# Forgetting attention: the decay row added by a second matrix product instead of by broadcast rows from DRAM, with the query blocks in ascending order

## The chip, the cores and the metric

The kernel runs on one core of a Trainium2 chip. The metric is the device time of one execution in microseconds (us). All times below are of that core.

## The reference, cut to what matters

The program is one forward pass of four layers over 512 positions of width 1024. The change is in the second layer, the odd one, and there in its attention of 12 heads of 128 dimensions:

```
def forgetting_attention(q, k, v, f_logit, f_bias, q_g, k_g):
    q = rms_norm(q.reshape(bsz, seq, C_HEADS, C_DIM), q_g)...
    k = rms_norm(k.reshape(bsz, seq, C_HEADS, C_DIM), k_g)...
    log_f = jax.nn.log_sigmoid(f_logit + f_bias)
    cum = jnp.cumsum(log_f, axis=1).transpose(0, 2, 1)
    def block(start, qb, cqb):
        causal = q_pos[:, None] >= k_pos[None, :]
        s = einsum('bhqd,bhkd->bhqk', qb, k) * scale
        s = s + (cqb[..., :, None] - cum[:, :, None, :])
        p = softmax(where(causal, s, -inf))
        return einsum('bhqk,bhkd->bhqd', p, v)
```

The term `cqb` is the same for a whole row of the scores and drops out of the softmax. What is left to add to the scores is one row of 512 numbers for each head, minus `cum` of that head, the same row for every query. `odd_layer` projects the normalised input to q, k, v, gates and so on, runs this attention and a cross attention over 256 memory positions, multiplies by silu gates and projects back.

## The kernel before, in words

**Large products.** A weight matrix is streamed in units of up to 4 x 128 rows by 512 columns. Each unit is loaded to `raw` (two buffers), ScalarE makes `w_hi` of it (L1019, 2048 columns at once), VectorE makes `w_lo` = raw - w_hi in four pieces (L1431), and TensorE multiplies high and low parts in three products of each tile (`three`, L1787 to L1789) into PSUM `G`. A chunk of 512 output columns takes two units. A unit has four slots m = 0 to 3 on TensorE, each of 12 products of 512 columns. ScalarE may start `w_hi` of unit n + 2 only when unit n is finished on TensorE, and VectorE starts its slot work of a new unit with a piece of `w_lo` that needs this `w_hi`. All engines run their instructions in the order written.

**Attention hosted in the slots.** The 12 heads are worked in three groups of four. A group's attention is "hosted" by the chunks that follow: at the start of each slot of the large product every engine first does one attention slot t. Slot 0 of a group lies in the second slot of the silu chunk, slots 3, 7, 11 and 15 open a unit (t = 3 and 11 the second unit of a chunk, 7 and 15 a new chunk or, in the last group, the output projection). In slot t:

- TensorE (`pe_slot`): in every fourth slot the product of the probabilities and v of a finished head (L1831, four block rows of 512, 384, 256 and 128 columns); then the transposes of step t - 2's probabilities (L1843, one for each 128 keys); then step t's scores, query block i of a head against the keys 0 to 128(i + 1) (L1854), into a bank of PSUM `X`.
- VectorE (`dve_slot`): adds the row and takes the maximum of the scores (L1493, out to `att`), negates it (L1497, "score"), and then divides step t - 1's exponentials by their sum (L1505, L1512, "p_ready").
- ScalarE (`act_slot`): copies step t - 2's transposed probabilities (L1058) and takes the exponential of step t (L1076).

A head has four steps, one for each block of 128 queries. Before, this attention (kind "C") takes them in descending order, i = 3, 2, 1, 0; the other kinds ascend.

**The decay row before.** In the stage "forget" VectorE scans the sums of all 12 heads into `cum` (12 partitions x 512, L1722). SyncE's queue stores them to DRAM (L756), waits, and loads heads 0 to 2 back, each broadcast over 128 partitions, to one of three buffers `c_row` (L759). The rows of the nine later heads are loaded from ScalarE's queue, each when the last step of the head three before it has its exponentials (L1081). GpSimd masks the row's 128-column diagonal block of each step in place (L940, affine_select), which is possible because the steps descend: a block once masked is not read by a later step other than as masked or left out. VectorE waits for "row_masked" and reads the row as the second operand of L1493. GpSimd also does the squares of the q and k chunks (L983), in one queue with the masks.

Of the kernel before, what the change touches and what calls it, by code (L numbers as in the profile page):

```python
# [5 lines left out]
F32 = mybir.dt.float32  # L6
F32R = mybir.dt.float32r
I32 = mybir.dt.int32
ALU = mybir.AluOpType
# [118 lines left out]
def build(nc, w, out, upto=None):  # L128
# [3 lines left out]
    with ExitStack() as ctx:  # L132
# [3 lines left out]
        def sem(name):  # L136
            return ctx.enter_context(nc.semaphore(name))
# [84 lines left out]
        cum = big[0:C_HEADS, 20, :]  # L222
        c_row = [att[:, 17, :], att[:, 19, :], big[:, 21, :]]
        dC = nc.dram_tensor("forget_sums", (C_HEADS, SEQ), F32).ap()

# [123 lines left out]
        def is_last(s, t):  # L349

            return 0 <= t < len(s.steps) and t % TT == TT - 1

        def attention(kind, heads, y0, gate):


            s = Stage("attend", akind=kind, heads=heads, y0=y0, aux={}, operand=state["operand"], gate=gate)
            s.i = ("attention", kind, len(plan))
            s.n = state["n"]
            s.steps = [(hd, TT - 1 - i if kind == "C" else i) for hd in range(heads) for i in range(TT)]
            s.slots = len(s.steps) + (5 if kind == "A" else 3)  # L360
            return s

        def plan_slot(s, t):
            if not 0 <= t < s.slots:
                return
            if s.akind == "prep":
                return plan_prep_slot(s, t)
            if s.akind == "s5":
                return plan_s5_slot(s, t)
            use, kind, T = s.aux, s.akind, len(s.steps)  # L370
            if kind == "A" and is_last(s, t - 5):
                use["ot", s.steps[t - 5][0]] = aux("y", s.i, s.steps[t - 5][0])
            if is_last(s, t - 3):
                hd = s.steps[t - 3][0]
                if kind == "A":
                    use["pv", hd] = aux("on_ready", s.i, hd)
                    mark("o_squared", s.i, hd)
                    mark("on_ready", s.i, hd)
                else:
                    use["pv", hd] = aux("y", s.i, hd)  # L380
                    mark("y", s.i, hd)
            if kind == "A" and is_last(s, t - 5):
                mark("y", s.i, s.steps[t - 5][0])
            if 0 <= t - 2 < T:
                use["pt", t - 2] = aux("pt_copied", s.i, t - 2)
                mark("pt_copied", s.i, t - 2)
            if t < T:
                for m in range(2 if kind == "A" else 1):
                    use["qk", t, m] = aux(*(("exp_done", s.i, t) if kind == "X" else ("score", s.i, t)))
                mark("score", s.i, t)  # L390
                mark("exp_done", s.i, t)
                mark("p_ready", s.i, t)
                if kind == "C":
                    mark("row_masked", s.i, t)
            if t == s.slots - 1:
                state["y"] = ("y", s.i, s.heads - 1)
# [71 lines left out]

        c_mix = []

        def plan_odd():
# [3 lines left out]
            plan_owed_stage(owed)  # L475
            s = stage("forget", kt_ready=state["kt_ready"], n=state["n"])
            mark("wc_split", 0)
            s.aux = aux("f_logit", s.i)
            for name in ("f_one", "f_logit", "f_log", "log_f", "cum_done"):
                mark(name, s.i)  # L480
            state["forget"] = s
            plan_chunks([("qk", "N", dict(name="oxq", dst=8, hd=128)), ("silu", "T", dict(dst=12))])
            before, at = attention("X", X_HEADS, 12, plan[-1].i), 0
            for g in range(3):
# [3 lines left out]
                before, at = attention("C", 4, 4 * g, len(plan)), 7  # L488
                c_mix.append(before)
                plan_chunks([("silu", "T", dict(dst=4 * g))], [(before, -1)])  # L490
# [182 lines left out]
        out_done = sem("out_done")  # L673
        c_sum_stored = sem("c_sum_stored")
        c_row_loaded = [sem(f"c_row_loaded{i}") for i in range(3)]
        s5_lam_loaded = sem("s5_lam_loaded")
# [22 lines left out]
        e_norm, e_down, o_down = state["e_norm"], state["e_down"], state["o_down"]  # L699
        forget = state["forget"]  # L700
        qk_chunks = [s for s in plan if s.kind == "chunk" and s.ev in ("qk", "memkv")]
# [8 lines left out]
        def _(sp):  # L710
# [28 lines left out]
            for n in range(NUSED):  # L739
# [8 lines left out]
                if n == 16:  # L748
                    sp.wait_ge(s5_k_stored, 16 * KT)
                    for t in range(8):  # L750
                        for a in range(2):
                            sp.dma_start(dL[16 * t:16 * t + 16, :, a, :],
                                         dK[16 * a:16 * a + 16, :, P - 16 * t:2 * P - 16 * t]).then_inc(s5_l_made, 16)
                if n == forget.n + 3:
                    sp.wait_ge(*at_("cum_done", forget.i))
                    sp.dma_start(dC, cum).then_inc(c_sum_stored, 16)  # L756
                    sp.wait_ge(c_sum_stored, 16)
                    for hd in range(3):
                        sp.dma_start(c_row[hd], dC[hd].partition_broadcast(P)).then_inc(c_row_loaded[hd], 16)  # L759
                if n == e_down.n + 7:  # L760
# [82 lines left out]
        def _(pool):  # L843
# [85 lines left out]

            def pool_c_rows(s, ts):  # L930

                for t in ts:
                    hd, i = s.steps[t]
                    H = s.y0 + hd
                    d = c_row[H % 3][:, P * i:P * i + P]
                    if t % TT:
                        pool.wait_ge(*at_("score", s.i, t - 1))
                    else:
                        pool.wait_ge(c_row_loaded[H % 3], 16 * (H // 3 + 1))
                    pool.affine_select(out=d, in_=d, compare_op=ALU.is_ge, fill=BIG, base=0, pattern=[[-1, P]],  # L940
                                       channel_multiplier=1).then_inc(*by("row_masked", s.i, t))

            pool.memset(ident[:, :], 0.0).then_inc(consts, 1)
# [17 lines left out]
            for n in range(NUSED):  # L961
# [8 lines left out]
                if n == e_down.n + 1:  # L970
                    pool_s5_table()
                for s in c_mix:
                    if s.n + 4 == n:
                        pool_c_rows(s, range(15))
                for k, s in enumerate(qk_chunks):
                    if s.n + 2 == n:
                        for m in range(s.T):
# [5 lines left out]
                            pool.tensor_tensor(sq[:, m, :], x, x, ALU.mult).then_inc(*by("q_squared", s.i, m))  # L983
                for s in c_mix:
                    if s.n + 4 == n:
                        pool_c_rows(s, range(15, 16))

# [21 lines left out]
        def _(act):  # L1009
# [25 lines left out]
            def act_slot(s, t):  # L1035
# [15 lines left out]
                if 0 <= t - 2 < T:  # L1051
                    hd, i = s.steps[t - 2]
                    nb = 2 if s.akind == "X" else i + 1
                    if hd and (t - 2) % TT == 0:
                        act.wait_ge(*at_("aux_ready", s.aux["pv", hd - 1]))
# [12 lines left out]
                if t < T:  # L1068
# [9 lines left out]
                    ins.then_inc(*by("exp_done", s.i, t))  # L1078
                    H = s.y0 + s.steps[t][0] + 3
                    if s.akind == "C" and is_last(s, t) and H < C_HEADS:  # L1080
                        act.dma_start(c_row[H % 3], dC[H].partition_broadcast(P)).then_inc(c_row_loaded[H % 3], 16)  # L1081
                if t == s.slots - 1:
# [241 lines left out]
        def _(dve):  # L1324
# [136 lines left out]
            def dve_slot(s, t):  # L1461
# [8 lines left out]
                T = len(s.steps)  # L1470
                maps = 2 if s.akind == "A" else 1
                if t < T:
                    hd, i = s.steps[t]
# [8 lines left out]
                    for m in range(maps):  # L1482
# [4 lines left out]
                        else:  # L1487
                            if s.akind == "A":
                                b = junk[:, 1, 384 - P * i:512]
                            else:  # L1490
                                dve.wait_ge(*at_("row_masked", s.i, t))
                                b = c_row[head % 3][:, 0:L]
                            ins = V.tensor_tensor_reduce(  # L1493
                                out=att[:, 16 + o + m, 0:L], in0=X[:, a % 4, 0:L], in1=b,
                                scale=1.0, scalar=BIG, op0=ALU.add, op1=ALU.max, accum_out=mx[:, o + m:o + m + 1])
                    link("dve", dve, ins)
                    V.tensor_scalar(nmx[:, o:o + maps], mx[:, o:o + maps], -1.0, None, ALU.mult)\  # L1497
                        .then_inc(*by("score", s.i, t))
                if 1 <= t <= T:
                    i = s.steps[t - 1][1]  # L1500
# [127 lines left out]
            for s in plan:  # L1628
# [83 lines left out]
                elif s.kind == "forget":  # L1712
# [8 lines left out]
                    dve.wait_ge(*at_("f_one", s.i))  # L1721
                    V.tensor_tensor_scan(cum, f_one, f_t, 0.0, ALU.mult, ALU.subtract).then_inc(*by("cum_done", s.i))  # L1722
                elif s.kind == "down":
                    G_n = len(s.groups)
# [52 lines left out]
        def _(pe):  # L1777
# [22 lines left out]
            def pe_slot(s, t):  # L1800
# [44 lines left out]
                if t < T:  # L1845
                    hd, i = s.steps[t]
                    q = att[:, hd + (8 if s.akind == "X" else 0), i * P:(i + 1) * P]
                    for m in range(2 if s.akind == "A" else 1):
                        b = bank(s.aux["qk", t, m])
# [3 lines left out]
                        elif s.akind == "C":  # L1853
                            ins = pe.matmul(b[:, 0:L], q, att[:, 4 + hd, 0:L], start=True, stop=True)  # L1854
                        else:
# [213 lines left out]
```

## Time and profile before

| | |
|---|---|
| median of 3 runs | 2672.58 us (2672.45 to 2673.11) |
| profiled execution, its own time | 2672.58 us |
| span of its core, first to last instruction | 2670.8 us |
| TensorE busy | 2418.7 us (91%) |
| VectorE busy | 1401.0 us (52%) |
| ScalarE busy | 971.8 us (36%) |
| GpSimd busy | 242.5 us (9%) |
| mean granted TensorE clock | 0.946 of 2.4 GHz |

Busy time is the union of an engine's instructions. Products on TensorE overlap, so a product's recorded duration is longer than the distance to the next one; in the chain of work that ended last the distance is shown. A float32 product is recorded as two instructions of the same form.

### The profile page before, as it was taken

What the parts mean: (1) busy time and instruction counts of PE and PEld (TensorE: products, weight loads), DVE (VectorE), ACT (ScalarE), POOL (GpSimd) and SP (SyncE); (2) the same over time, 40 slices, a digit from 0 to 9 for tenths busy, and PEclk for the clock granted to TensorE, in tenths of its full rate; (3) what the DMA queues carried; (4) which work ended last, traced back from release to release, by engine and by line L of the source; (5) the groups of instructions that cost most, each with busy time, mean ns of one, the idle gap of its engine ahead of it and who ended that gap; (6) DMA issues with size and microseconds to landing.
All of it is one profiled execution on the core that took longest, in us unless ns stands there. A gap on an engine that the chain in (4) does not pass through costs nothing.

```text
span 2670.8 us, 29005 instructions
## 1 busy us (share of the span) xinstructions
PE 2418.7 (91%) x11014; PEld 1928.0 (72%) x11014; DVE 1401.0 (52%) x2837; ACT 971.8 (36%) x1312; POOL 242.5 (9%) x300
## 2 busy tenths in 40 slices
PE   4789989799599999988889899999898998899998
PEld 3667667578487777766788688878686556688877
DVE  6875565746445454444544444454344675455543
ACT  3334434332443434442213322233333784322232
POOL 6541000034001111100000000000001000000000
PEclk9889999899799999999958899999999899899999
DMA  6344112125122222223542233322221001233222
GB/s 171 105 147 127 64 48 80 32 79 174 63 92 68 86 84 79 83 87 126 178 134 91 75 99 95 95 79 95 79 95 63 1 0 48 63 95 95 95 80 95
DMA packets 193110, 236.63 MB, mean 89 GB/s; under 512 B 39659, under 2 KB 121026, under 8 KB 192974
## 3 DMA queue, kind: packets, MB, share of 16 engines
q1 hardware_dynamic: 170959, 211.86, 24.9%
q10 hardware_dynamic: 22015, 22.92, 2.8%
q8 instruction: 90, 1.47, 0.2%
q14 instruction: 46, 0.38, 0.0%
HBM read 215.84 MB, written 23.09 MB: 89 GB/s over the span
## 4 chain that ended last, share of the span: by engine, by line
PE 81%; DVE 9%; ACT 4%; issue 4%; SPq 1%; DMA 1%; ACTq 0%; POOLq 0%; DVEq 0%
PE G L1787 22%; PE G L1789 21%; PE G L1788 21%; ACT w_hi L1019 2%; PE X L1904 2%; PE X L1939 1%; PE G L2020 1%; PE G L2023 1%; PE X L2032 1%; PE X L2010 1%; PE X L1796 1%; PE X L1843 1%; DVE w_lo L1431 1%; PE X L1831 1%; PE X L1857 1%
## 5 line engine op out<-in xcount | busy, mean ns | idle before, releaser
L1431 DVE TENSOR_TENSOR w_lo<-raw,w_hi 128x512 fp32r<-128x512 f32 x696 | 485.2, 739 | 604.9 <-ACT w_hi L1019 604.7
L1787 PE MATMUL G<-w_hi,u_hi 128*128 128x512 f32 x1600 | 654.0, 409 | 24.1 <-issue 16.3
L1019 ACT ACTIVATE w_hi<-raw 128x2048 fp32r<-128x2048 f32 (+1 forms) x176 | 333.6, 1895 | 827.9 <-PE G L1789 793.4
L1789 PE MATMUL G<-w_hi,u_lo 128*128 128x512 f32 x1600 | 631.2, 394 | 0.0
L1788 PE MATMUL G<-w_lo,u_hi 128*128 128x512 f32 x1600 | 630.7, 394 | 0.0
L1787 PE MATMUL G<-u_hi,w_hi 128*128 128x512 f32 x1120 | 452.1, 404 | 0.0
L1788 PE MATMUL G<-u_lo,w_hi 128*128 128x512 f32 x1120 | 439.8, 393 | 0.0
L1789 PE MATMUL G<-u_hi,w_lo 128*128 128x512 f32 x1120 | 439.4, 392 | 0.0
L1787 PEld LDWEIGHTS G<-w_hi,u_hi 128*128 128x128 f32 x1600 | 305.7, 191 | 99.1 <-issue 26.0
L1789 PEld LDWEIGHTS G<-w_hi,u_lo 128*128 128x128 f32 x1600 | 304.8, 191 | 66.7
L1788 PEld LDWEIGHTS G<-w_lo,u_hi 128*128 128x128 f32 x1600 | 305.7, 191 | 63.6 <-issue 2.2
L1787 PEld LDWEIGHTS G<-u_hi,w_hi 128*128 128x128 f32 x1120 | 212.9, 190 | 58.3 <-issue 13.7
L1788 PEld LDWEIGHTS G<-u_lo,w_hi 128*128 128x128 f32 x1120 | 213.0, 190 | 44.6 <-issue 1.4
L1789 PEld LDWEIGHTS G<-u_hi,w_lo 128*128 128x128 f32 x1120 | 212.4, 190 | 45.4
L983 POOL TENSOR_TENSOR work<-att 128x512 f32<-128x512 f32 x68 | 76.9, 1133 | 1349.1 <-ACT att L1024 1348.9
L1729 DVE TENSOR_TENSOR u_lo<-big,u_hi 128x512 fp32r<-128x512 f32 x132 | 86.9, 723 | 154.2 <-ACT u_hi L1300 154.2
L1939 PE MATMUL X<-ident,att 128*128 128x128 f32 x256 | 47.7, 363 | 101.0 <-DVE att L1635 98.6
L1939 PEld LDWEIGHTS X<-ident,att 128*128 128x128 f32 x256 | 42.5, 193 | 107.2 <-DVE att L1635 101.5
L1076 ACT ACTIVATE att<-att,small 128x256 f32<-128x256 f32 (+3 forms) x112 | 62.6, 559 | 102.7 <-DVE small L1497 102.6
L1058 ACT ACTIVATE att<-X 128x256 f32<-128x256 f32 (+3 forms) x112 | 47.0, 419 | 117.4 <-PE X L1843 117.4
L1843 PE MATMUL X<-ident,att 128*128 128x128 f32 x264 | 49.5, 282 | 43.0 <-DVE work L1522 21.5
L1843 PEld LDWEIGHTS X<-ident,att 128*128 128x128 f32 x264 | 32.2, 142 | 64.3 <-issue 28.4
(289 smaller groups left out, 2436.6 us busy)
## 6 DMA issues: line engine op xcount, KB each, us to landing
raw<-in_ffn_w_up SPq DMA_DIRECT2D x88, 512.0 KB, 4.7
raw<-in_e_w_in SPq DMA_DIRECT2D x56, 512.0 KB, 4.7
raw<-in_o_w_in SPq DMA_DIRECT2D x56, 512.0 KB, 4.5
raw<-in_ffn_w_down SPq DMA_DIRECT2D x40, 512.0 KB, 4.5
raw<-in_e_w_out SPq DMA_DIRECT2D x16, 512.0 KB, 4.5
raw<-in_o_w_out SPq DMA_DIRECT2D x16, 512.0 KB, 4.3
raw<-in_a_w_glu SPq DMA_DIRECT2D x16, 512.0 KB, 4.0
raw<-in_w_kv SPq DMA_DIRECT2D x16, 512.0 KB, 4.6
```

The lines of the kernel that those rows point to most:

```text
L983: pool.tensor_tensor(sq[:, m, :], x, x, ALU.mult).then_inc(*by("q_squared", s.i, m))
L1019: nc.scalar.activation(w_hi[:, n % HL, 0:kn], raw[:, n % RAW, 0:kn], ACT.Copy).then_inc(w_hi_done, 1)
L1058: nc.scalar.activation(att[:, 20:20 + nb, i * P:(i + 1) * P], X[:, a % 4, 0:nb * P].rearrange("p (a b) -> p a b", b=P), ACT.Copy).then_inc ...
L1076: ins = nc.scalar.activation(S, src, ACT.Exp, bias=nmx[:, c:c + 1], accum_out=rs[:, c:c + 1])
L1431: V.tensor_tensor(w_lo[:, n % HL, k], raw[:, n % RAW, k], w_hi[:, n % HL, k].bitcast(F32), ALU.subtract).then_inc(w_lo_done, 1)
L1729: V.tensor_tensor(u_lo[:, 4 * (l % 2) + j, :], big[:, k, :], u_hi[:, 4 * (l % 2) + j, :].bitcast(F32), ALU.subtract).then_inc(*by("u_ready ...
L1787: pe.matmul(out, lh, rh, start=start, stop=False)
L1788: pe.matmul(out, lh, rl, start=False, stop=False)
L1789: return pe.matmul(out, ll, rh, start=False, stop=stop)
L1843: ins = pe.transpose(b[:, j * P:(j + 1) * P], S[:, j * P:(j + 1) * P], ident[:, :])
L1904: ins = pe.matmul(b[a][:, NSUP * g + 1:NSUP * g + NSUP], Z[r, c, g, :], S[r, c, g, 0:NSUP - 1], start=False, stop=g == 3 and c == 1)
L1939: ins = pe.transpose(b[:, t * P:(t + 1) * P], xn_view[:, t, k * P:(k + 1) * P], ident[:, :])
```

## The change

The steps of a head now ascend. The rows are no longer stored, loaded or masked. VectorE writes, for each head, a block `row` of 12 partitions x 512 columns that is `cum` times one column of the identity, so that only the head's own partition is not zero; TensorE multiplies 12 rows of ones with it and adds the result to the scores in PSUM. The causal mask comes from `bias_tile`, which VectorE turns into zeros and -3e38 in the stage "forget". In the first slot of a group the row is made by VectorE ahead of everything else of the slot, for the later heads after "score" of the last step of the head before and ahead of that slot's "p_ready".

```diff
-        c_row = [att[:, 17, :], att[:, 19, :], big[:, 21, :]]
-        dC = nc.dram_tensor("forget_sums", (C_HEADS, SEQ), F32).ap()
+        row = big[0:C_HEADS, 21, :]
...
-            return 0 <= t < len(s.steps) and t % TT == TT - 1
+            return 0 <= t < len(s.steps) and s.steps[t][1] == TT - 1
...
-            s.steps = [(hd, TT - 1 - i if kind == "C" else i) for hd in range(heads) for i in range(TT)]
+            s.steps = [(hd, i) for hd in range(heads) for i in range(TT)]
...
-                if n == forget.n + 3:
-                    sp.wait_ge(*at_("cum_done", forget.i))
-                    sp.dma_start(dC, cum).then_inc(c_sum_stored, 16)
-                    sp.wait_ge(c_sum_stored, 16)
-                    for hd in range(3):
-                        sp.dma_start(c_row[hd], dC[hd].partition_broadcast(P)).then_inc(c_row_loaded[hd], 16)
...
-            def pool_c_rows(s, ts):
-                for t in ts:
-                    hd, i = s.steps[t]
-                    H = s.y0 + hd
-                    d = c_row[H % 3][:, P * i:P * i + P]
-                    if t % TT:
-                        pool.wait_ge(*at_("score", s.i, t - 1))
-                    else:
-                        pool.wait_ge(c_row_loaded[H % 3], 16 * (H // 3 + 1))
-                    pool.affine_select(out=d, in_=d, compare_op=ALU.is_ge, fill=BIG, base=0, pattern=[[-1, P]],
-                                       channel_multiplier=1).then_inc(*by("row_masked", s.i, t))
...
-                    H = s.y0 + s.steps[t][0] + 3
-                    if s.akind == "C" and is_last(s, t) and H < C_HEADS:
-                        act.dma_start(c_row[H % 3], dC[H].partition_broadcast(P)).then_inc(c_row_loaded[H % 3], 16)
...
+                if t == 0:
+                    if s.akind == "C":
+                        dve.wait_ge(*at_(*s.operand))
+                        V.tensor_scalar(row, cum, ident[0:C_HEADS, s.y0:s.y0 + 1], None, ALU.mult)\
+                            .then_inc(*by("row_ready", s.i, 0))
...
-                            if s.akind == "A":
-                                b = junk[:, 1, 384 - P * i:512]
-                            else:
-                                dve.wait_ge(*at_("row_masked", s.i, t))
-                                b = c_row[head % 3][:, 0:L]
+                            b = junk[:, 1, :] if s.akind == "A" else bias_tile[:, :]
                             ins = V.tensor_tensor_reduce(
-                                out=att[:, 16 + o + m, 0:L], in0=X[:, a % 4, 0:L], in1=b,
+                                out=att[:, 16 + o + m, 0:L], in0=X[:, a % 4, 0:L], in1=b[:, 384 - P * i:512],
...
+                    if s.akind == "C" and i == TT - 1 and hd < s.heads - 1:
+                        V.tensor_scalar(row, cum, ident[0:C_HEADS, head + 1:head + 2], None, ALU.mult)\
+                            .then_inc(*by("row_ready", s.i, hd + 1))
...
                     V.tensor_tensor_scan(cum, f_one, f_t, 0.0, ALU.mult, ALU.subtract).then_inc(*by("cum_done", s.i))
+                    for o in range(0, 512, 512):
+                        link("dve", dve, V.tensor_scalar(bias_tile[:, :], bias_tile[:, :], -1.0e30, 1.0e30, ALU.is_lt,
+                                                         ALU.mult))
+                        link("dve", dve, V.tensor_scalar(bias_tile[:, :], bias_tile[:, :], -3.0e8, None, ALU.mult))
...
+                    if s.akind == "C" and i == 0:
+                        pe.wait_ge(*at_("row_ready", s.i, hd))
...
-                            ins = pe.matmul(b[:, 0:L], q, att[:, 4 + hd, 0:L], start=True, stop=True)
+                            pe.matmul(b[:, 0:L], q, att[:, 4 + hd, 0:L], start=True, stop=False)
+                            ins = pe.matmul(b[:, 0:L], ones[0:C_HEADS, :], row[:, 0:L], start=False, stop=True)
```

## Rows read from the trace of the kernel before

**Rows 1.** Waits of TensorE, 872 to 1200 us: us in total, times, longest us.

```profile
PE X L1843 <- DVE att L1512: 10.2, 12, 3.3
```

**Rows 2.** Chain that ended last, in a head of the second group: start, us, what.

```profile
1028.18 0.65 PE X L1854 x2
1031.59 2.16 PE X L1831 x8
1033.74 0.44 PE X L1843 x4
```

**Rows 3.** Timeline at slot 0 of the first group: start, us, what.

```profile
874.96 1.02 PE L1854 MATMUL X<-att 128*128 128x512 f32 x2
...
876.61 0.68 DVE L1493 CUSTOM_DVE_ANT_0 att<-X,att 128x512 f32<-128x512 f32 x1
```

**Rows 4.** Timeline of slot 11 of the first group; idle before and its releaser in brackets.

```profile
922.66 0.69 DVE L1431 TENSOR_TENSOR w_lo<-raw,w_hi 128x512 fp32r<-128x512 f32 x1 [2.78 <-ACT w_hi L1019]
923.27 0.28 DVE L1493 CUSTOM_DVE_ANT_0 att<-X,big 128x128 f32<-128x128 f32 x1
...
923.86 0.35 DVE L1512 TENSOR_SCALAR att<-att,small 128x256 f32<-128x256 f32 x1
...
920.46 0.49 PE L1843 MATMUL X<-ident,att 128*128 128x128 f32 x3
...
924.26 0.44 PE L1843 MATMUL X<-ident,att 128*128 128x128 f32 x2 [0.33 <-DVE att L1512]
```

**Rows 5.** Timeline of TensorE: first rows of slots 6, 8, 15 and 16, first group.

```profile
896.86 2.32 PE L1831 MATMUL X<-att 128*128 128x512 f32 x8
...
907.28 0.44 PE L1843 MATMUL X<-ident,att 128*128 128x128 f32 x2 [1.18 <-DVE att L1512]
...
937.46 0.49 PE L1843 MATMUL X<-ident,att 128*128 128x128 f32 x3
...
941.69 0.44 PE L1843 MATMUL X<-ident,att 128*128 128x128 f32 x2 [0.76 <-DVE att L1512]
```

**Rows 6.** Groups of VectorE by line and form: busy us, mean ns.

```profile
L1493 DVE CUSTOM_DVE_ANT_0 att<-X,att 128x512 f32<-128x512 f32 x8 | 5.5, 690 | 5.3 <-PE X L1854 5.3
L1512 DVE TENSOR_SCALAR att<-att,small 128x384 f32<-128x384 f32 x12 | 6.3, 524 | 0.4
L1478 DVE TENSOR_SCALAR work<-bias_tile 128x512 f32<-128x512 f32 x8 | 3.4, 421 | 0.0
L1715 DVE TENSOR_SCALAR att<-X,f_bias 12x512 f32<-12x512 f32 x1 | 0.7, 737 | 8.1 <-PE X L1789 8.1
```

**Rows 7.** Timeline of TensorE: the first row after four idle stretches.

```profile
1165.97 0.69 PE L1843 MATMUL X<-ident,att 128*128 128x128 f32 x2 [3.26 <-DVE att L1512]
...
1431.77 0.80 PE L1787 MATMUL G<-w_hi,u_hi 128*128 128x512 f32 x1 [2.51 <-DVE u_lo L1591]
...
2006.48 0.65 PE L1939 MATMUL X<-ident,att 128*128 128x128 f32 x4 [2.10 <-DVE u_lo L1639]
...
2236.15 0.47 PE L1787 MATMUL G<-w_hi,u_hi 128*128 128x512 f32 x1 [2.22 <-issue]
```

**Rows 8.** Stretches: length, busy PE, PEld, DVE, ACT, POOL, PEclk, DMA share, GB/s.

```profile
1006.00:1024.00 18.00, 16.65 (x74) 12.62 (x74) 7.99 (x27) 12.91 (x21) 1.24 (x4) 1.00 0.23 74
...
1431.80:1435.80 4.00, 4.00 (x11) 3.20 (x12) 1.90 (x3) 3.95 (x4) 0.00 (x0) 0.61 0.36 127
2006.50:2010.50 4.00, 3.99 (x23) 3.02 (x24) 4.00 (x7) 3.33 (x6) 0.00 (x0) 1.00 0.01 4
...
2237.10:2241.10 4.00, 4.00 (x12) 3.09 (x12) 4.00 (x8) 1.87 (x4) 0.00 (x0) 0.57 0.00 0
```

**Rows 9.** Chain of work: two heads' scores of 384 keys, 64 rows each.

```profile
302.34 0.84 PE X L1857 x4
```

**Rows 10.** Timeline after the scan in the stage "forget".

```profile
742.88 2.46 DVE L1431 TENSOR_TENSOR w_lo<-raw,w_hi 128x512 fp32r<-128x512 f32 x4
...
746.60 1.92 ACT L1019 ACTIVATE w_hi<-raw 128x2048 fp32r<-128x2048 f32 x1 [5.61 <-PE G L1789]
```

More of the change, by code:

```diff
@@ L357, in attention @@
             s.i = ("attention", kind, len(plan))
-            s.n = state["n"]
-            s.steps = [(hd, TT - 1 - i if kind == "C" else i) for hd in range(heads) for i in range(TT)]
+            s.steps = [(hd, i) for hd in range(heads) for i in range(TT)]
             s.slots = len(s.steps) + (5 if kind == "A" else 3)
@@ L392, in plan_slot @@
                 mark("p_ready", s.i, t)
-                if kind == "C":
-                    mark("row_masked", s.i, t)
+                if kind == "C" and s.steps[t][1] == 0:
+                    mark("row_ready", s.i, s.steps[t][0])
             if t == s.slots - 1:
@@ L467, in plan_even @@
             state["e_down"] = plan_down(16)
-        c_mix = []
         def plan_odd():
@@ L475, in plan_odd @@
             plan_owed_stage(owed)
-            s = stage("forget", kt_ready=state["kt_ready"], n=state["n"])
+            s = stage("forget", kt_ready=state["kt_ready"])
             mark("wc_split", 0)
@@ L480, in plan_odd @@
                 mark(name, s.i)
-            state["forget"] = s
             plan_chunks([("qk", "N", dict(name="oxq", dst=8, hd=128)), ("silu", "T", dict(dst=12))])
@@ L488, in plan_odd @@
                 before, at = attention("C", 4, 4 * g, len(plan)), 7
-                c_mix.append(before)
                 plan_chunks([("silu", "T", dict(dst=4 * g))], [(before, -1)])
@@ L673, in build @@
         out_done = sem("out_done")
-        c_sum_stored = sem("c_sum_stored")
-        c_row_loaded = [sem(f"c_row_loaded{i}") for i in range(3)]
         s5_lam_loaded = sem("s5_lam_loaded")
@@ L699, in build @@
         e_norm, e_down, o_down = state["e_norm"], state["e_down"], state["o_down"]
-        forget = state["forget"]
         qk_chunks = [s for s in plan if s.kind == "chunk" and s.ev in ("qk", "memkv")]
@@ L971, in _ @@
                     pool_s5_table()
-                for s in c_mix:
-                    if s.n + 4 == n:
-                        pool_c_rows(s, range(15))
                 for k, s in enumerate(qk_chunks):
@@ L983, in _ @@
                             pool.tensor_tensor(sq[:, m, :], x, x, ALU.mult).then_inc(*by("q_squared", s.i, m))
-                for s in c_mix:
-                    if s.n + 4 == n:
-                        pool_c_rows(s, range(15, 16))
         tri_at, TRI = [0, 512, 896, 1152], 1280
@@ L1053, in act_slot @@
                     nb = 2 if s.akind == "X" else i + 1
-                    if hd and (t - 2) % TT == 0:
+                    if hd and i == 0:
                         act.wait_ge(*at_("aux_ready", s.aux["pv", hd - 1]))
```

## The prediction, made before the change was run

> **What bounds the kernel now.** I read four views. The page first: TensorE is busy 91% of the span, VectorE 52%, GpSimd 9%. So an edit counts by the TensorE time it adds, and by the waits of TensorE it makes or ends. Then TensorE's waits over the three groups of heads, 872 to 1200 us [rows 1]: only 10.2 us, in 12 waits, stand for the transposes that wait for "p_ready" (what else TensorE waits for there belongs to the output projection's own operands, which the change leaves alone). Nothing in that stretch waits for a mask, a row or its load. Third the chain inside one head [rows 2], for prices. Fourth the timelines of the slots that open a unit [rows 4, 5], because all 12 waits are there, and of slot 0 [rows 3].
>
> Prices on TensorE. The product of probabilities and v is four products of 512, 384, 256 and 128 columns, in eight passes: 2.16 us [rows 2]. That is 0.216 us for each 128 columns of a float32 product. Scores of 384 columns take 0.65 us, the same rate. One transpose takes 0.11 us (0.44 for four). From 1028.18 + 0.65 to 1031.59 us are the 12 large products of a slot: 2.76 us.
>
> **What the change adds on TensorE.** Each score product gets a second one of the same columns, 12 rows deep. 48 of them, for a head 128 + 256 + 384 + 512 = 1280 columns. Before has no product 12 rows deep. Bounds: if its time went by rows, 12/128 of 2.16 us, or 0.2 us a head; if it goes by columns, 2.16 us a head. The nearest row is the first layer's scores, 64 rows deep: two heads in different halves of the rows take 0.84 us for 384 columns [rows 9], against 2 x 0.65 = 1.30 us one after the other. So a shallow product may overlap another that uses other rows; it isn't itself faster. Here the partner is 128 rows deep on both sides, so I take columns: 12 x 2.16 = **25.9 us**, all on the path, as TensorE sets it.
>
> The Trainium skill, "TensorE: Matmul & The Clock Gate", section "Why this matters for your kernels", says that a single matmul 32 rows deep takes the time of one 128 deep, and that only tiles in different row groups gain. By that the sum keeps its 25.9 us; by time in proportion to rows it would be 2.4 us in that place.
>
> **The row in slot 0.** Before, the first scores start at 874.96 us, with no wait. VectorE is then still behind ScalarE's `w_hi`, does two pieces of `w_lo`, and begins L1493 at 876.61 us [rows 3]. Now the row takes that place, and TensorE waits for it ahead of its first score. The row is 12 x 512, SBUF to SBUF. Nearest rows: 0.42 us (L1478, from SBUF) and 0.74 us (L1715, 12 partitions from PSUM) [rows 6]; I take 0.45 with the passing on, nearer the first, as its source is SBUF. Wait: 876.61 + 0.45 + 0.05 - 874.96 = 2.15 us, in three groups **6.5 us**. The other two groups show the same 1.66 us between the same two starts. Queued behind it on TensorE is all that slot's large work.
>
> **The slots that open a unit (t = 3, 7, 11, 15).** Before, such a slot holds step i = 0: three transposes, 128 columns of scores and 12 large products, 0.33 + 0.22 + 2.76 = 3.31 us. TensorE started slot 11 at 920.46 us and slot 12 at 924.26 [rows 4]: 3.80, so 0.5 us is lost. VectorE's chain sets that: `w_lo` begins 2.2 us into the slot, L1493 0.61 later, "p_ready" 1.0 after that.
> After, the slot holds i = 3: two transposes, 4 x 0.43 of scores, 2.76, together 4.70 us. VectorE's chain grows by L1493 on 512 instead of 128 columns (0.69 - 0.28 = 0.4), by L1512 on 384 instead of 256 (0.52 - 0.35 = 0.15, [rows 4, 6]) and by the next head's row, 0.45: 1.0 us, to 4.80. It is nearly as long as TensorE's work. So:
> - t = 3 and 11: wait 0.5 becomes 0.1, -0.4 each.
> - t = 7: from slot 6 to slot 8 was 907.28 - 896.86 = 10.42 us [rows 5] for 2.16 + 0.44 + 0.43 + 2.76 + 3.31 = 9.10 of work. The chain ran over ScalarE: exponential, table load, two silus, `w_hi`. Slot 6 now has its scores ready 0.5 us later and 0.25 us more on VectorE and ScalarE (384 columns for 256); with the 1.0 above, 12.2 us for 11.0 of work: -0.15.
> - t = 15: 4.23 us for 3.31 [rows 5]; no row is made after the last head, so the chain grows by 0.55 to 4.78 for 4.70: -0.85.
> The sum is -1.8 us for a group. In the last group the output projection's pieces stand in VectorE's way: slot 11 waited 3.26 us [rows 7], becoming about 3.0, and slot 15 goes from 0.5 to nothing: -1.45. All three: **-5.0 us**. The other slots have 1 us or more of slack: in t = 4, "p_ready" of 512 columns is there 2.2 us into a slot of 3.5.
>
> **Edits costed at nothing.** The loads, the store and GpSimd's 48 masks: no TensorE wait names them. GpSimd's squares move up, but their users start later anyway. The two passes over `bias_tile` (0.9 us by L1478's price) delay `w_lo` pieces that finish about 745.3 us, for a unit that TensorE begins near 746.5 us [rows 10]; TensorE asks for the fourth piece 2 us into it. If that cover were gone it would be 0.9 us once. SyncE's queue loses a wait ahead of a weight load; no `w_hi` waits for weights there.
>
> **The clock.** Of TensorE's idle stretches between 2.1 and 3 us three in five are followed by about 3 us at the lower of its two levels, 1.2 GHz; three of the five are shown: 2.22 and 2.51 us were followed by 4 us at 0.57 and 0.61, 2.10 us by 1.00 [rows 7, 8]. Four microseconds at 0.6 lose 1.6 us. The three new waits of 2.15 us are of that size. I take two of three: **+3.2 us**; the range takes none and all.
>
> **Sum.** 25.9 + 6.5 - 5.0 + 3.2 = +30.6 us on 2672.58, the profiled execution's own time, which is also the median: **2703 us**, 1.1% slower. A change under 0.2% (5.3 us) can't be told from none.
>
> **Rivals.**
> - *Overlap.* The second product overlaps the first, as the 64-row pairs do. For 384 columns that saves 0.45 us, nothing at 128, so 0 + 0.22 + 0.45 + 0.65 = 1.3 us a head; in slots 3, 7 and 11 VectorE's chain of 4.8 us then shows and takes most of the last term back, leaving about 11 us saved: 2692. Against it: the partner uses all rows.
> - *Time by rows.* The products cost 2.4 us. Then the slots are bound by VectorE: about 1.4 us a group more waiting than before, plus 6.5 and 3.2 for slot 0: 2687.
> - *VectorE becomes the bound.* The row costs 0.74 and every small step behind it adds: 0.3 us in 12 places and half-clock stretches longer than 3 us: 2710.
> - *Not slower.* Only the clock is large enough. Its mean is 0.946, so 1% of it is about 27 us; if the shift of later work moves idle stretches so that the mean rises to 0.955 or more, the change is repaid. Some 17 half-clock stretches of 1.6 us would have to vanish; the stage itself is at 1.00 already [rows 8]. That the change does less than it says I see no room for: the products are issued whatever the data.
>
> **How the numbers follow.** Forecast 0.76; overlap 0.06; time by rows 0.03; VectorE as bound 0.13; not slower 0.02. Around the forecast, no half clock gives 2700 and a row of 0.74 with all three gives 2706, and the phase of later half-clock stretches may shift by a few: 2696 to 2710, which leaves out the first two rivals and the last. Slower 0.98 less a little for what I overlook: 0.97; same 0.02; faster 0.01.
>
> **What would show it.** Right: 96 new TensorE records 12 rows deep, as long as L1854's; a head's 48 large and all its own products adding up to 18.5 us more or less where 16.3 stood; TensorE idle about 2.15 us at the three slots 0, released by VectorE's row; waits for "p_ready" of about 5 us instead of 10.2, in seven or eight places. Wrong if the new records lie inside the old ones' time, if slot 0's wait is hidden, or if the clock after 1200 us differs.

## The result, and the profile after

The kernel after runs in 2721.77 us (median of 4, 2720.59 to 2723.42) against 2672.68 for the kernel before beside it: ratio 1.0182, 95% interval 1.0170 to 1.0194, or 49 us more. The forecast was 2703 us, 30.6 more, in a range of 2696 to 2710. The sign was right, the size was not, and the time lies 12 us outside the range. The change costs 18.5 us more than the sum had.

The profiled execution has a span of 2722.2 us and a mean granted clock of 0.944 (0.946 before). The page's first line of engines:

```profile
PE 2468.2 (91%) x11110; PEld 1945.3 (71%) x11110; DVE 1397.0 (51%) x2851; ACT 972.3 (36%) x1312; POOL 226.3 (8%) x252
```

There are 96 more instructions on TensorE, as the change says, and 49.5 us more of busy time. So most of the time went into TensorE's own work (its busy time also grows where the granted clock is low) and not into waits.

TensorE's large products are the same in both kernels, so they can be counted off as marks. The 1100 of them that cover the three groups take 349.1 us before (from 872.1 to 1221.2 us) and 399.8 us after (from 875.6 to 1275.4): 50.7 more. This is called the attention stretch below. Of the rest of the 51.4 us between the two spans, 3.5 us more came ahead of it and 2.8 less behind it, where TensorE runs the same instructions and the granted clock fell at other places (570 to 600 us: 1.00 before, 0.89 after).

The waits of the three groups, 870 to 1260 us (us in total, times, longest us), answer to [rows 1]:

```profile
PE X L1829 <- issue: 6.2, 3, 2.1
PE X L1816 <- DVE att L1480: 4.8, 4, 2.3
```

L1829 is the score product now, L1816 the transposes, L1480 "p_ready". Three waits of 2.1 us at the slots 0 are new, and the waits for "p_ready" fell from 10.2 to 4.8 us. Forecast were 6.5 and 5.2. One wait of a large product in the last group, with no releaser shown, also fell, from 3.6 to 2.1 us; the forecast had taken it as unchanged. Now the chain of work that ended last in steps 2 and 3 of the first head, which answers to [rows 2] (start, us, what; L1829 scores, L1830 the new product, the G lines the large products):

```profile
890.25 0.65 PE X L1829 x2
890.90 0.84 PE X L1830 x2
891.74 0.42 PE G L1760
...
892.39 0.24 PE G L1762
...
894.92 0.86 PE X L1829 x2
895.78 1.05 PE X L1830 x2
896.83 0.43 PE G L1760
897.27 0.24 PE G L1761
```

Here lie most of the missing microseconds. The scores of 384 columns take 0.65 us as before, but the new product of the same 384 columns takes 0.84, and that of 512 takes 1.05 where the scores take 0.86. Those of 128 and 256 columns take 0.41 and 0.62 in the same chain. The excess is 0.19 us whatever the width. And the first large product behind each takes 0.42 or 0.43 us where its neighbours take 0.23 or 0.24, 0.2 more again. The weight loads in these places, from the timeline of the weight loads (idle before in brackets), show the same from the other side:

```profile
890.83 0.29 PEld L1830 LDWEIGHTS X<-big,upper 12*128 12x128 f32 x2 [0.55 <-issue]
891.67 0.19 PEld L1760 LDWEIGHTS G<-u_hi,w_hi 128*128 128x128 f32 x1 [0.55 <-issue]
...
892.00 0.19 PEld L1762 LDWEIGHTS G<-u_hi,w_lo 128*128 128x128 f32 x1
```

Between products of equal depth a load runs while the product ahead still streams: the load at 892.00 us serves the product that starts in the chain at 892.39. The load of the 12-row weights starts at 890.83, only 0.07 us ahead of the scores' end at 890.90, and the 128-row load that comes behind starts as late, at 891.67 for an end at 891.74. Summed: 48 x (0.19 + 0.20) = 18.7 us, for a miss of 18.5.

The other terms stand in three small views. Slot 0 of the first group, timelines of TensorE and VectorE ([rows 3] before):

```profile
880.69 0.46 PE L1829 MATMUL X<-att 128*128 128x128 f32 x2 [2.08 <-issue]
```

```profile
878.90 1.29 DVE L1394 TENSOR_TENSOR w_lo<-raw,w_hi 128x512 fp32r<-128x512 f32 x2 [10.05 <-ACT w_hi L985]
880.12 0.47 DVE L1438 TENSOR_SCALAR big<-big,ident 12x512 f32<-12x512 f32 x1
```

The row takes 0.47 us, starts when the two pieces of `w_lo` are through, and TensorE starts 0.1 us after its end: 2.08 us of wait for the 2.15 forecast. The view names no releaser ("issue"); that it is the row follows from this order of times and from experiment 8. Slot 3 of the same group, VectorE and then TensorE ([rows 4] show a slot of its kind before):

```profile
896.74 0.69 DVE L1394 TENSOR_TENSOR w_lo<-raw,w_hi 128x512 fp32r<-128x512 f32 x1 [3.64 <-ACT w_hi L985]
897.35 0.68 DVE L1457 CUSTOM_DVE_ANT_0 att<-X,bias_tile 128x512 f32<-128x512 f32 x1
...
898.15 0.46 DVE L1465 TENSOR_SCALAR big<-big,ident 12x512 f32<-12x512 f32 x1
...
898.72 0.42 DVE L1480 TENSOR_SCALAR att<-att,small 128x384 f32<-128x384 f32 x1
```

```profile
894.54 0.38 PE L1816 MATMUL X<-ident,att 128*128 128x128 f32 x2
...
899.66 0.49 PE L1816 MATMUL X<-ident,att 128*128 128x128 f32 x3
```

The slot is 5.12 us long: the 4.70 of the forecast and the 0.4 of the two changes of depth. VectorE's chain is through at about 899.1, 4.6 us into it, so nothing waits. The clock in the 4 us behind the three new waits (length, busy time of PE, PEld, DVE, ACT, POOL, PEclk, DMA share, GB/s):

```profile
881.00:885.00 4.00, 4.00 (x14) 3.08 (x13) 1.66 (x5) 0.50 (x2) 0.00 (x0) 0.66 0.17 18
1013.40:1017.40 4.00, 4.00 (x14) 3.11 (x15) 1.65 (x5) 0.49 (x2) 0.00 (x0) 0.75 0.11 9
1146.00:1150.00 4.00, 3.98 (x18) 3.12 (x18) 1.65 (x5) 0.50 (x2) 0.00 (x0) 1.00 0.06 11
```

Two of the three starts were followed by the lower level of 1.2 GHz for part of the time. Over the 8 us from 881 and from 1013 us the granted clock was 0.79 each time, a loss of 8 x (0.21 + 0.21) = 3.4 us; 3.2 was forecast. But the last group has more of it than before:

```profile
1182.00:1198.00 16.00, 13.25 (x40) 9.69 (x40) 9.95 (x23) 7.54 (x15) 0.00 (x0) 0.68 0.20 65
1215.00:1222.00 7.00, 6.94 (x27) 5.24 (x27) 2.81 (x9) 1.58 (x4) 0.00 (x0) 0.76 0.31 91
1250.00:1258.00 8.00, 6.46 (x16) 5.05 (x17) 4.03 (x7) 2.33 (x5) 0.00 (x0) 0.57 0.67 245
```

These three lose 10.2 us. Before, the attention stretch lost 5.0 us in all, in three stretches of 6 us at 0.72 (from 1140, 1164 and 1198 us), each begun in or just behind a wait of more than 3 us. So the lower level took 8.6 us more than before in this execution, not 3.2. The account of the attention stretch is then 25.9 (columns) + 18.7 (changes of depth) + 6.2 - 5.4 - 1.5 (waits) + 8.6 (clock) = 52.5 for the 50.7 us measured; part of the time at the lower level is idle and loses nothing.

### The profile page after: what moved, and what is told of

It is laid out like the page before. It is cut to its first block, busy times and chain, and to the rows that moved or that the text cites. A ratio compares the mean times of both kernels' runs of the same rounds, so it can differ in the third digit from the quotient of the medians.

```text
span 2722.2 us, 29106 instructions
## 1 busy us (share of the span) xinstructions
PE 2468.2 (91%) x11110; PEld 1945.3 (71%) x11110; DVE 1397.0 (51%) x2851; ACT 972.3 (36%) x1312; POOL 226.3 (8%) x252
## 4 chain that ended last, share of the span: by engine, by line
PE 83%; DVE 9%; issue 3%; ACT 3%; SPq 1%; DMA 1%; ACTq 0%; POOLq 0%; DVEq 0%
PE G L1760 22%; PE G L1761 21%; PE G L1762 21%; PE X L1880 2%; PE X L1915 2%; PE G L1996 1%; ACT w_hi L985 1%; PE G L1999 1%; PE X L2008 1%; PE X L1816 1%; PE X L1769 1%; PE X L1830 1%; PE X L1986 1%; DVE w_lo L1394 1%; PE X L1804 1%
## 5 line engine op out<-in xcount | busy, mean ns | idle before, releaser
L1915 PEld LDWEIGHTS X<-ident,att 128*128 128x128 f32 x256 | 43.7, 197 | 107.6 <-DVE att L1603 102.4
L1042 ACT ACTIVATE att<-att,small 128x128 f32<-128x128 f32 (+3 forms) x112 | 62.5, 559 | 131.0 <-DVE small L1461 130.9
L1024 ACT ACTIVATE att<-X 128x128 f32<-128x128 f32 (+2 forms) x112 | 46.9, 419 | 134.9 <-PE X L1816 134.9
L1816 PE MATMUL X<-ident,att 128*128 128x128 f32 x264 | 49.1, 280 | 37.7 <-DVE work L1490 21.5
L1457 DVE CUSTOM_DVE_ANT_0 att<-X,bias_tile 128x128 f32<-128x128 f32 (+3 forms) x48 | 23.5, 489 | 108.7 <-PE X L1830 108.7
```

Source lines behind the costliest of these rows:

```text
L1024: nc.scalar.activation(att[:, 20:20 + nb, i * P:(i + 1) * P], X[:, a % 4, 0:nb * P].rearrange("p (a b) -> p a b", b=P), ACT.Copy).then_inc ...
L1042: ins = nc.scalar.activation(S, src, ACT.Exp, bias=nmx[:, c:c + 1], accum_out=rs[:, c:c + 1])
L1816: ins = pe.transpose(b[:, j * P:(j + 1) * P], S[:, j * P:(j + 1) * P], ident[:, :])
L1915: ins = pe.transpose(b[:, t * P:(t + 1) * P], xn_view[:, t, k * P:(k + 1) * P], ident[:, :])
```

## The experiments

Two theories for the missing 18.5 us. *Switch*: TensorE pays about 0.2 us whenever the depth in rows changes between two neighbours. *Its rivals*: the price belongs to each shallow product, to a second product into the same bank, to these operands, or to the new order of the steps. Times are medians; each run was timed beside the kernel before on the same chip, whose medians were 2671.8 (experiments 1 to 4), 2671.0 (5 to 8) and 2669.4 us (9 to 11), so a difference across these sets is uncertain by some 2 us. The length of the attention stretch in the profiled execution is given where it settles something.

**1. The second product 128 rows deep.**

```diff
+        row_deep = big[:, 21, :]
         row = big[0:C_HEADS, 21, :]
...
+                    link("dve", dve, V.memset(row_deep, 0.0))
...
-                            ins = pe.matmul(b[:, 0:L], ones[0:C_HEADS, :], row[:, 0:L], start=False, stop=True)
+                            ins = pe.matmul(b[:, 0:L], ones[0:128, :], row_deep[0:128, 0:L], start=False, stop=True)
```

> The kernel after with one change: the second product is 128 rows deep instead of 12 (the 116 added rows of the row block are zero, set once). The kernel after is 49 us slower than before; its second products cost 0.41, 0.62, 0.84 and 1.05 us in the chain instead of 0.21, 0.43, 0.65 and 0.86, and the large product behind each takes 0.43 instead of 0.23. Theory 'switch': TensorE pays about 0.2 us whenever the depth in rows changes between neighbours, twice in each of 48 steps, 19 us. Then this kernel loses all of that: about 2703 us. Rival 'accumulation': the 0.2 us belongs to a second product into the same bank, or to one whose operands are the ones and the row. Then nothing changes: 2722 us.

Measured: 2702.27 us, ratio 1.0114 (1.0098 to 1.0131). That is 19.5 us less than the kernel after, for an edit that adds 116 rows of useless work to each product; the attention stretch takes 380.3 us for 399.8. The time is also within 1 us of the forecast for the change itself, which is in part luck, as its waits for "p_ready" show (experiment 9). The chain of work in its second group (L1831 scores, L1832 the new product):

```profile
1044.12 0.43 PE X L1831 x2
1044.56 0.43 PE X L1832 x2
1047.72 2.16 PE X L1806 x8
1049.99 0.65 PE X L1831 x2
1050.64 0.65 PE X L1832 x2
```

Each pair is equal now, and every product goes at the 0.216 us for 128 columns that the forecast took. Same bank, same operands in kind, same order: these rivals fall.

**2. No second product.** Its two lines on TensorE are replaced by the single one of before, so this kernel leaves the decay out of the scores.

> The kernel after without the second product (the decay row is left out of the scores; the row blocks are still made and waited for). Switch theory: 26 us of columns and 19 us of switches go, but VectorE's chain of 4.8 us in the slots that open a unit shows more, by about 1.4 us a group: 2680 to 2682 us. If only the columns counted it would be about 2700.

Measured: 2686.46 us, ratio 1.0054 (1.0036 to 1.0072), 4 us above the expectation of 2680 to 2682 and 14 below the rival's 2700. Of 45 us of added work in TensorE's queue only 35 come back. Its waits say where the rest is:

```profile
PE X L1816 <- DVE att L1480: 14.1, 12, 3.6
PE X L1829 <- issue: 6.2, 3, 2.1
```

The waits for "p_ready" are 14.1 us instead of 4.8, so 9.3 of the 10 us are VectorE's chain, which the products had covered. Without the products the ascending order with its row is no gain: this kernel is some 15 us slower than before, with 6.2 us of waits in slot 0 and 3.9 more for "p_ready".

**3. The second product twice.** The decay is added twice.

```diff
+                            pe.matmul(b[:, 0:L], ones[0:C_HEADS, :], row[:, 0:L], start=False, stop=False)
                             ins = pe.matmul(b[:, 0:L], ones[0:C_HEADS, :], row[:, 0:L], start=False, stop=True)
```

> The kernel after with the second product issued twice in a row (the decay is added twice). The third product has the depth of the one ahead of it. Switch theory: it costs its columns alone, 12 x 2.16 = 26 us less what hides behind VectorE's waits: 2743 to 2748 us. Rival 'each shallow product costs 0.2 us more': 2753 to 2758 us.

Measured: 2745.83 us, ratio 1.0278 (1.0260 to 1.0295), 24.1 us above the kernel after. The third product costs its columns (25.9, of which 1.2 are hidden in waits for "p_ready", 3.6 for 4.8) and no more. By form (busy us, mean ns), L1830 the first of the two and L1831 the second:

```profile
L1830 PE MATMUL X<-big,upper 12*128 12x512 f32 x24 | 13.4, 640 | 0.0
L1831 PE MATMUL X<-big,upper 12*128 12x512 f32 x24 | 12.2, 587 | 0.0
```

A shallow product behind a shallow one has a recorded mean of 587 ns, that of the deep scores ahead being 594. The price is not the product's, it is the change's.

**4. The kernel before with a second product 12 rows deep.**

```diff
-                            ins = pe.matmul(b[:, 0:L], q, att[:, 4 + hd, 0:L], start=True, stop=True)
+                            pe.matmul(b[:, 0:L], q, att[:, 4 + hd, 0:L], start=True, stop=False)
+                            ins = pe.matmul(b[:, 0:L], ones[0:12, :], below[0:12, P - 1:P].to_broadcast([12, L]),
+                                            start=False, stop=True)
```

> The kernel before with a second product, 12 rows deep, added to each of the 48 scores (ones times a column of zeros read again and again, so the scores don't change); the broadcast rows, the masks and the descending order stay. Switch theory: 26 + 19 = 45 us, less up to 0.5 us in nine of the slots whose wait it hides: 2713 to 2718 us. Rival: the price belongs to the new order or to the row's late arrival; then the product alone costs 26 us or less: 2695 to 2699.

Measured: 2713.79 us, ratio 1.0154 (1.0133 to 1.0175). Broadcast rows, masks and descending order are all there, its operands are others than the row and it adds nothing, and 42 of the 49 us come with the product alone.

**5 and 6. 64 and 96 rows deep.** The first experiment with 64 and with 96 in the place of 128.

> The kernel after with the second product 64 rows deep (52 added rows of zeros). 128 deep it ran in 2702 us, 12 deep in 2722. If a product pays whenever it is less than the full array deep, or whenever it is up to half of it, this is 2722 us. If the price falls with the rows that are missing, it is about 2713.

> The kernel after with the second product 96 rows deep (84 added rows of zeros). Theory 'size class': a product more than 64 rows deep is handled like one of 128, so this is 2702 us. Rival 'any other depth': 2722 us.

Measured: 2722.00 us with 64 rows (1.0190, 1.0173 to 1.0207) and 2703.89 with 96 (1.0116, 1.0101 to 1.0131). The price is all there at 64 (the attention stretch takes 399.8 us, as with 12) and gone at 96 (382.7 us); it doesn't fall with the rows from 12 to 64. No depth between 64 and 96 was run. The new product of 512 columns by form, with 64 rows and with 96:

```profile
L1832 PE MATMUL X<-big,upper 64*128 64x512 f32 x24 | 13.5, 641 | 0.0
```

```profile
L1832 PE MATMUL X<-big,upper 96*128 96x512 f32 x24 | 12.3, 592 | 0.0
```

**7. The kernel before with a second product 128 rows deep.** Experiment 4 with 128 for 12.

> The kernel before with a second product 128 rows deep of ones times a column of zeros, as the run with 12 rows (2714 us) but for the depth. Switch theory: 19 us less than that run, less what VectorE's chain then shows again: 2694 to 2698 us. Rival (the 0.2 us is a matter of order or of accumulation): 2714 us.

Measured: 2695.33 us, ratio 1.0088 (1.0073 to 1.0103), 18.5 less than with 12 rows. So the same difference stands three times, in both kernels: 19.5 (after, 12 against 128), 18.1 (after, 64 against 96), 18.5 (before, 12 against 128); in the attention stretch alone 19.5, 17.1 and 19.0. The rows in the chain gave 18.7. That these agree so closely is in part chance: between the kernel after and experiment 1, for one, the changes of depth hide 3.2 us of waits for "p_ready" (4.8 for 8.0), and the lower clock level takes some 5 us more (granted clock over the stretch 0.97 for 0.98).

**8. Slot 0 repaired as well.** Experiment 1, and the row of a group's first head is made in the stage "forget" or after the last score of the group before.

```diff
-                if t == 0:
-                    if s.akind == "C":
-                        dve.wait_ge(*at_(*s.operand))
-                        V.tensor_scalar(row, cum, ident[0:C_HEADS, s.y0:s.y0 + 1], None, ALU.mult)\
-                            .then_inc(*by("row_ready", s.i, 0))
...
-                    if s.akind == "C" and i == TT - 1 and hd < s.heads - 1:
+                    if s.akind == "C" and i == TT - 1 and head < C_HEADS - 1:
+                        key = (s.i, hd + 1) if hd < s.heads - 1 else (c_mix[(head + 1) // 4].i, 0)
                         V.tensor_scalar(row, cum, ident[0:C_HEADS, head + 1:head + 2], None, ALU.mult)\
-                            .then_inc(*by("row_ready", s.i, hd + 1))
+                            .then_inc(*by("row_ready", *key))
...
+                    dve.wait_ge(*at_("cum_done", s.i))
+                    V.tensor_scalar(row, cum, ident[0:C_HEADS, 0:1], None, ALU.mult)\
+                        .then_inc(*by("row_ready", c_mix[0].i, 0))
```

> The kernel after with the second product 128 rows deep, and the row of each group's first head made ahead of the group (in the stage forget, or after the last score of the group before) instead of in slot 0. The run without that second edit took 2702 us, with three waits of 2.1 us at the slots 0. If the term of the forecast for slot 0 holds (6.5 us, and up to 3.2 us of clock behind them): 2693 to 2696 us. Rival: the waits are repaid in the following slots, where VectorE's chain takes over: 2699 to 2702 us.

Measured: 2690.22 us, ratio 1.0069 (1.0054 to 1.0084), 12.1 less than experiment 1; the expectation was 6 to 9. The attention stretch takes 370.7 us for 380.3, 9.6 less, against 9.7 for the forecast's two terms for slot 0 and the clock behind it; the three waits at the slots 0 are gone. What the execution gained beyond that lies outside it, where the two kernels differ in nothing on TensorE: behind it 7.0 us less, and the mean granted clock of the whole rose from 0.947 to 0.950.

**9. Descending order with the deep product.**

```diff
-            s.steps = [(hd, i) for hd in range(heads) for i in range(TT)]
+            s.steps = [(hd, TT - 1 - i if kind == "C" else i) for hd in range(heads) for i in range(TT)]
```

The places that ask for a head's first or last step follow.

> The kernel after with the second product 128 rows deep and a head's steps descending again (i = 3, 2, 1, 0; the row in slot 0 and after the last step as before). Against the ascending run of 2702 us: the forecast had the ascending order let TensorE's work of 4.7 us cover VectorE's chain of 4.8 in the slots that open a unit. Descending, such a slot holds 3.5 us of work for a chain of 3.8 + 0.45 for the row: a wait of about 0.7 where the ascending one has 0.1, in 9 slots, and 0.7 for 0.1 at the fourth: 2702 + 7 = 2709 us. Rival: the order doesn't matter and only the row's place does: 2702.

Measured: 2707.33 us, ratio 1.0143 (1.0129 to 1.0156). The median is 5.1 us above that of the ascending run; against the kernel before beside each it is 7.5, and the attention stretch takes 387.5 us for 380.3, 7.2 more. Waits for "p_ready" in the stage, descending and then ascending (experiment 1):

```profile
PE X L1818 <- DVE att L1481: 11.3, 11, 3.4
```

```profile
PE X L1818 <- DVE att L1481: 8.0, 4, 3.5
```

The direction and the size are as expected, 7 us. The waits for "p_ready" are 3.3 us of it; a large product's wait without a shown releaser (3.4 for 2.5) and more time at the lower clock level (0.97 for 0.98) make up most of the rest.

This kernel also shows what the loads, the store and GpSimd's masks were worth. It differs from experiment 7 by the rest of the change: their removal, and the row made on VectorE. Its attention stretch is 16.7 us longer (387.5 for 370.8), of which 6.2 are the waits at the slots 0 and 5.1 the longer waits for "p_ready" (11.3 for 6.2); the lower granted clock, 0.97 for 0.99, accounts for about the rest. No gain from the removal is left to see.

**10. The kernel before, attention slot first on VectorE.** All of this pointed to another repair: VectorE reaches a slot's attention only behind a piece of `w_lo` that waits for `w_hi`. The edit reaches every layer whose chunks and projections host attention, not this layer alone.

```diff
+                        first = s.host is not None and s.host.akind in ("X", "A", "C")
+                        if first:
+                            dve_slot(s.host, s.host_at + b)
                         if s.nu == 4 and b % 2 == 0:
                             w_low(s.n + b // 2 + 1)
                         elif s.nu == 2 and b % 4 < 3:
                             w_low(s.n + b // 4 + 1, ((0,), (1,), (2, 3))[b % 4])
-                        if s.host is not None:
+                        if s.host is not None and not first:
                             dve_slot(s.host, s.host_at + b)
```

and the same exchange in the projections.

> The kernel before with one other order on VectorE: in chunks and projections that host attention, the attention slot comes ahead of the pieces of w_lo instead of behind them. If the waits for p_ready (15 us in the whole kernel for this line, 21.5 for the output norm's, which keep their length) come from VectorE standing behind w_hi, they go: 10 to 15 us of waits and up to 5 of clock, 2655 to 2664 us. Rival: the pieces of w_lo now come late for TensorE and the time is given back: 2670 or more.

Measured: 2655.09 us, ratio 0.9945 (0.9931 to 0.9958), 14 us less than the kernel before. This is faster than both kernels; the attention stretch takes 341.3 us for 349.1, so 7.8 us of the gain lie there. Waits of TensorE for "p_ready" over the whole execution, 15.1 us in the kernel before, and for the output norm, 21.5 before:

```profile
PE X L1846 <- DVE work L1522: 22.9, 6, 4.8
...
PE X L1846 <- DVE att L1512: 4.0, 4, 2.7
```

**11. All repairs on the kernel after.** Experiment 8 with the order of experiment 10.

> The kernel after with the second product 128 rows deep, the first rows made early (2690 us so far) and VectorE's attention slot ahead of w_lo. It keeps 26 us of columns. If that is what remains of the change, it lies 24 to 26 us above the kernel before with the same order on VectorE: about 2684 us, still slower than before. Rival: the product hides in waits once VectorE is early: 2672 or less.

Measured: 2682.23 us, ratio 1.0036 (1.0023 to 1.0048), 27.1 above experiment 10, and 24.8 in the attention stretch (366.1 for 341.3). What remains between the two forms is about the price of the columns, 25.9 us.

## Why the prediction was wrong, step by step

- *The product is priced by its columns, 12 x 2.16 = 25.9 us.* Right for the columns, and this is the step that failed: it counted the product and not its place between two products of another depth. 18.7 us were left out. The argument chose between time by rows and time by columns; both were bounds for the product alone. The price could have been read. In [rows 9] two heads' scores, 64 rows each in different halves, took 0.63 and 0.84 us for 256 and 384 columns (the first figure from the row ahead of it in the same chain), so 0.21 for each 128 columns and 0.21 on top. I took the shortness of 0.84 for an overlap, which it is, and did not ask for the constant. The price of the way out stood there too, 0.43 us for the first large product behind:

```profile
298.64 0.63 PE X L1857 x4
299.27 0.43 PE G L1787
299.70 0.23 PE G L1788
```

The Trainium skill, "TensorEngine Tiling (Array Packing)", section "Key Properties", says that changing the tiling mode, not just the tile, drains TensorE. If products of 12 and 64 rows stand in another mode than those of 96 and 128, which no view names, the runs agree: 0.2 us at each change, none at 96 rows and the whole at 64.
- *The row in slot 0, 6.5 us.* Right: 6.2 us in three waits that end 0.1 us behind VectorE's row, and that are gone in experiment 8.
- *The slots that open a unit, -5.0 us.* The size was right by luck: 10.2 became 4.8 us. The forecast had "p_ready" waits of 5.2 us for a product that costs its columns alone. That product is in experiment 1, and there they were 8.0 us: the order and the products' columns took 2.2 us off, not 5.0. In the kernel after the changes of depth lengthen each such slot by a further 0.4 us and cover VectorE's chain more fully. Against a descending order with the same row the ascending one is worth 7 us in the attention stretch (experiments 1 and 9), of which 3.3 are these waits. The terms given for the last group also add up to -1.3, not -1.45, which changes little.
- *The clock, 3.2 us.* Right for what it was meant for: two of the three starts, 3.4 us. Too small for the attention stretch: the lower level took 8.6 us more than before in the profiled execution, as the last group had more of it too. The forecast had no term for that, and why it fell so is not shown. The 3.5 us more ahead of the stretch and the 2.8 less behind it, on the same instructions, show how far such shifts go.
- *Edits at nothing.* Right as far as shown: no wait in the stage names a load, a store or GpSimd, and experiments 7 and 9 leave no gain for removing them. It was not tested alone. The one wait of a large product that fell from 3.6 to 2.1 us had been taken as unchanged.
- *Rivals.* Overlap and time by rows are refuted by the rows of 0.84 and 1.05 us. VectorE as the bound (2710) is refuted: its waits shrank. No rival had a term for neighbours of different depth, so the range, made of the bounds for the product alone, could not hold it. By its own terms the rival of time by rows adds up to 2689, not 2687.

What stays open: whether the 0.2 us is a drain of the array or the load of the weights that can't run ahead of it. The rows show the load start late and the product behind it later by about the load's length (0.19 us), and both readings give the same time.

## What to carry to other kernels

Price a small product by its columns and then ask what stands beside it: 12 or 64 rows between products of 128 cost 0.2 us going in and 0.2 going out here, and padding the operand with zeros to 96 or 128 rows took both away. When a product is inserted at 48 places, a constant of 0.4 us weighs as much as most of its work. And where TensorE waits for a short chain on another engine, look first at what that engine has queued ahead of the chain; putting the chain first brought 14 us over the whole program without removing any work.

## What the runs showed of the hardware that was not expected

The product 96 rows deep costs as much as one of 128 and changes nothing for its neighbours (2703.9 against 2702.3 us); the one of 64 rows costs as much as one of 12 (2722.0 against 2721.8). Two products of 12 rows in sequence pay for one entry and one exit. The granted clock fell behind two of three idle stretches of equal length (2.06 to 2.08 us), with the same instructions ahead of and behind each, to 0.66 and 0.75 over 4 us, and not at all behind the third.
